# Eight-core decoder layer: attention heads in alternating pairs with two running sums and joint value products

## The chip, the cores and the metric

The kernel runs on the 8 cores of one Trainium2 chip. Each core takes one prompt of 2048 tokens (with 16 meta tokens ahead of it) and four of the 32 samples; weights are read by every core, and no core waits for another. The time is device microseconds of the slowest core. Each core has TensorE (PE, with its weight loads shown as PEld), VectorE (DVE), ScalarE (ACT), GpSimd (POOL) and SyncE (SP, which starts transfers); each runs its own list of instructions in order and waits on semaphores.

## What is computed

One layer of a hybrid decoder: a projection into q, k, v, a short gated convolution and merge gates; stick-breaking attention with 8 heads of 64; a gated merge, an output projection and a residual; then RMSNorm, SwiGLU, and a last RMSNorm. The part that matters here is the attention of the prompt:

```python
z = einsum('bqhd,bkhd->bhqk', q, k) * HEAD_DIM ** -0.5 + bias[h]
mask = (s_idx < q_pos) & (s_idx >= k_lo)
log_beta = log_sigmoid(z)
log_1m = where(mask, log_sigmoid(-z), 0.0)
suffix = cumsum(log_1m, axis=3, reverse=True) - log_1m
w = where(mask, exp(log_beta + suffix), 0.0)
o = einsum('bhqk,bkhd->bqhd', w, v)
```

A weight needs the sum of log(1 - beta) over all later keys. With sp = ln(1 + exp(z)), log_beta + suffix is z minus the sum of sp over this key and all later ones, so a sweep over the keys from the last to the first carries one running sum of sp for each head and query.

## The kernel before

**Steps.** The prompt's queries go in four blocks c of 512. For each block and head, the keys are swept in steps of two 128-key tiles, from the last pair of the diagonal to the first keys; `steps` lists (c, h, i), where i is the upper tile. A block has 8 heads of 2(c + 1) steps, then one meta step in which the 16 meta keys of all eight heads are done together: 17, 33, 49 and 65 steps, 164 in all. A head's first step works on the last 256 queries only. Before the change all steps of one head follow each other.

**What a step does.** TensorE writes the scores of step s (keys by queries, 128 x 2 x 512, one PSUM bank for each key tile, two such pairs in turn) by two 64-row matmuls (`att_z`, L909) and adds the mask on diagonal tiles (L912, L913). ScalarE computes e = exp(z + bias) (`att_exp1`, L1011) and sp = ln(1 + e) (`att_ln`, L1023). On the same banks TensorE adds minus the running sum over all later keys, summed over partitions by a matrix of -1 (`att_ones`, L932, not in a head's first step), and minus the sum inside the two tiles by a triangular matrix (`att_tri`, L944 and L945). ScalarE takes exp of that into w_t (`att_exp3`, L1037), and TensorE multiplies it with v into one half of PSUM bank 4: 64 output channels on partitions 0 to 63 for an even head, 64 to 127 for an odd one (`att_av`, L968; L965 clears the half in a first step). VectorE keeps the running sum S_t (`att_sum`: L1136 adds the two tiles of sp, L1138 adds them to S_t, L1146 casts S_t to bf16 into `sum_tile`; in a first step L1133 and L1134 take the place of the first two). When a head is done, VectorE copies its 64 rows out (`odrain`, L1387). e_t, sp_t, w_t and Sb have two buffers each, by the parity of the step.

**The order.** One list, `order`, is written at build time, and each engine walks it and picks its own items. Around step s it holds: sum s, one item of the samples' scores, tri s, exp1 s+1, exp3 s, a few fill matmuls, z s+2, ln s+1, ones s+1, av s, the head's drain if s is its last step, and a sample item of another kind if one is due.

**What fills the steps.** `give` spreads matmuls of other work over the steps (`rate`): the k, v, q projections of the next block (L812, L818, L821, drained by VectorE L1211, L1221, L1229 and cast by GpSimd) in blocks 0 and 1, the gated merge of an earlier block in blocks 2 and 3 (G and H at L849, output O at L852, four sigmoids on ScalarE at L1080 each merge). The samples' work runs beside it: an item "K" of each step is a gather of cached keys started by GpSimd (L1398), a product on GpSimd (L1461, which waits for the cast L1146 of the step that holds the item) and a reduction on VectorE (L1151). 16 of the 128 such items are done ahead of the attention. Then come items "V": four matmuls (L837) with gathered cached values, from the later part of block 3 on.

**Around it.** Block 0 begins at 244 us of the span, blocks 1, 2 and 3 at 309, 455 and 717 us, and the last meta step ends at 1062 us. Ahead of them stand norms and the first projections; behind them the last merge, the SwiGLU halves (L871, L876), and the rest of the samples. SBUF is cut by hand into regions; ATT holds the attention's tiles, and the later tiles aT and the down weights wd_h lie over regions that are free by then.

The build function holds the layout, the steps, the order and each engine's program.

Of the kernel before, what the change touches and what calls it, by code (L numbers as in the profile page):

```python
# [65 lines left out]
def build_program(cache_rows=NPHYS * 64):  # L66
# [36 lines left out]
    with contextlib.ExitStack() as es:  # L103
# [7 lines left out]
        def bank_b16(i, a):  # L111
# [11 lines left out]
        OF = top.sub(8 * K)  # L123
        ATT = top.sub(29 * K)
        HTR = top.sub(34 * K)
# [13 lines left out]
            for nm in ("ident16", "ustr", "sel", "gmix", "gffn", "sbb", "sbbm", "cw", "scT"))  # L139
# [51 lines left out]
        w_t = [ATT.take([128, 2, 512], BF16) for _ in range(2)]  # L191
        S_t = ATT.take([128, 512])
        pair_t = ATT.take([128, 512], BF16)
# [30 lines left out]


        FA = Region(arena, FF.cur, ATT.end)
        FH = Region(arena, HTR.start, HTR.end)
        FY = Region(arena, YCR.start, OTR.start + 4 * K)
        FO = Region(arena, OTR.start + 4 * K, end)
        aT = ([FA.take([128, HC], BF16) for _ in range(9)] + [FH.take([128, HC], BF16) for _ in range(3)]  # L230
              + [FY.take([128, HC], BF16)] + [FO.take([128, HC], BF16) for _ in range(3)])
        early = len(aT)
        assert FH.cur <= HTR.start + 8 * K and FY.cur <= YCR.start + 4 * K and FO.cur <= OTR.end
        wd_h = [r.take([128, NF // 2, D], BF16) for r in (FH, FO)]
        aT += [FH.take([128, HC], BF16) for _ in range(2)] + [FY.take([128, HC], BF16) for _ in range(4)]
        assert len(aT) == NF
        xrl = [Region(arena, DEC.start + 4 * K * i, DEC.end).take([128, D]) for i in range(4)]


        steps = []  # L240
        for c in range(4):
            for h in range(8):
                for i in range(4 * c + 3, 0, -2):
                    steps.append((c, h, i))
            steps.append((c, 8, -1))
# [200 lines left out]
        for s in range(NS):  # L446
            c = steps[s][0]
            if s == starts[c]:
                if c == 0:
                    fill += proj(1)  # L450
                elif c == 1:
                    fill += proj(2) + [e for e in proj(3) if e[1] != "q"]
                elif c == 2:
                    fill += [("g", "q", 3, n) for n in range(4)]
                    fill += [("i", "wo")] + [("i", "wm", 0, n) for n in range(3)] + merge(0)
                else:
                    fill += merge(1) + merge(2)
            emit("sum", s)
            if dec and dec[0][0] == "K":
                k_slot[dec[0]] = s  # L460
                sample_item(dec.pop(0))
            emit("tri", s)
            if s + 1 < NS:
                emit("exp1", s + 1)
            emit("exp3", s)
            give(rate(starts[c + 1] - 3 - s), True)
            if c < 2 and s + 2 == starts[c + 1]:
                give(10 ** 6, False)
            if s + 2 < NS:
                emit("z", s + 2)  # L470
            if s + 1 < NS:
                emit("ln", s + 1)
                emit("ones", s + 1)
            emit("av", s)
            if is_meta(s):
                for hq in range(4):
                    whole("MV", c, hq)
            elif last(s):
                emit("odrain", s)
            if dec and dec[0][0] != "K":  # L480
                sample_item(dec.pop(0))
# [238 lines left out]
        def sum_tile(s):  # L720
            c, h, i = steps[s]
            return Sfin[h] if last(s) else Sb[s % 2]

# [8 lines left out]
        def pe_program(pe):  # L732
# [185 lines left out]
            def att_ones(s):  # L918
# [4 lines left out]
                pe.wait_ge(e_made, s + 1)  # L923
                pe.wait_ge(Sb_made, number["sum", s - 1])
                if is_meta(s):
# [3 lines left out]
                else:  # L929
                    tu = 256 if second(s) else 0  # L930
                    for a in range(2):
                        pe.matmul(Z[:, a, tu:512], nones_b, sum_tile(s - 1)[:, tu:512], start=False, stop=True,  # L932
                                  skip_group_check=True)


            def att_tri(s):
# [10 lines left out]
                ins.then_inc(tri_done, 1)  # L947

            def att_av(s):
                c, h, i = steps[s]  # L950
                if is_meta(s):
                    return
                hq, p0 = head(s)
                t0 = cols(s)
                O = PB[4][p0:p0 + 64, :]
                if first(s):
                    g = 8 * c + h
                    if g == 0:
                        pe.wait_ge(*drained(*att_before[4]))
                        pe.wait_ge(vb_made, number["vcast", (3,)])  # L960
                    elif h == 0:
# [13 lines left out]
            for it in order:  # L975
# [5 lines left out]
                elif kd == "ones":  # L981
                    att_ones(it[1])
                elif kd == "tri":
                    att_tri(it[1])
                elif kd == "av":
                    att_av(it[1])
                elif kd == "part3":
                    pe.wait_ge(wt_made, NS)
                    pe.wait_ge(oF_made, 32)

# [124 lines left out]
        def dve_program(dve):  # L1115
# [8 lines left out]
            def att_sum(s):  # L1124
                if is_meta(s):
                    return
                sp = sp_t[s % 2]
                n = number["sum", s]
# [3 lines left out]
                if first(s):  # L1132
                    dve.memset(S_t[:, 0:256], 0.0)  # L1133
                    dve.tensor_tensor(S_t[:, 256:512], sp[:, 0, 256:512], sp[:, 1, 256:512], ALU.add).then_inc(S_made, 1)  # L1134
                else:
                    dve.tensor_tensor(pair_t, sp[:, 0, :], sp[:, 1, :], ALU.add).then_inc(pair_made, 1)  # L1136
                    dve.wait_ge(pair_made, n - 1 - (8 * steps[s][0] + steps[s][1]))
                    dve.tensor_tensor(S_t, S_t, pair_t, ALU.add).then_inc(S_made, 1)  # L1138
                if last(s):
# [43 lines left out]
            def drain(key):  # L1183
# [106 lines left out]
                elif kd == "MV":  # L1290
                    c, hq = key[1:]
                    dve.wait_ge(oF_made, 8 * c + 2 * hq + 2)
                    if c == 3 and hq == 0:
# [64 lines left out]
            for it in order:  # L1358
# [390 lines left out]
```

## Time and profile before

| | |
|---|---|
| Time, median of 3 runs | 1778.53 us (1778.1 to 1792.03) |
| The profiled execution | 1778.78 us |
| Its span, slowest core (core 6) | 1777.0 us; other cores from 1750.8 us |
| TensorE busy | 1423.8 us, 80% |
| VectorE busy | 947.7 us, 53% |
| ScalarE busy | 693.8 us, 39% |
| GpSimd busy | 691.0 us, 39% |
| Granted TensorE clock, mean of core 6 | 0.916 |

A row of the timeline gives start, duration, engine, line, operation and shapes, and in brackets the idle time of the engine just ahead of it with what ended it. Durations of matmuls overlap, since a matmul starts before the one ahead has left the array; the distance of two starts says what one costs. A row of waits says which line waited for which, the total in us, the number of waits and the longest. A row of windows gives each engine's busy time in a stretch with the number of instructions, the granted clock as a share of 2.4 GHz, the mean busy share of the DMA engines and GB/s.

### The profile page before, as it was taken

To read this page: it belongs to the slowest core of one execution; us is meant where nothing else is said; L and a number is where in the kernel's file an instruction comes from. 1 tells how busy PE (TensorE), PEld (TensorE's weight loads), DVE (VectorE), ACT (ScalarE), POOL (GpSimd) and SP (SyncE) were. 2 spreads that over 40 slices of the span, in tenths; PEclk is the share of its full clock that TensorE was granted. 3 is DMA by queue.
4 is the path that set the end of the run, shared out by engine and by line. 5 is a ranking of instruction groups with operands and counts; after the bars stand their busy time and mean duration, and the time that the engine had idled before them with its cause. 6 is when DMAs were issued, how large, how long until landed. Compare 5 with 4: busy or idle time off the path is not lost.

```text
span 1777.0 us, 23058 instructions; the slowest of 8 cores (1750.8 to 1777.0 us)
## 1 busy us (share of the span) xinstructions
PE 1423.8 (80%) x6844; PEld 566.6 (32%) x6844; DVE 947.7 (53%) x1521; ACT 693.8 (39%) x839; POOL 691.0 (39%) x536
## 2 busy tenths in 40 slices
PE   2587488887657878796999895689929889999998
PEld 1243233222212222232332232334303334444443
DVE  4478559899648879776555554522202235211122
ACT  1121035666537767676566774210101122211111
POOL 1129648888237877776344401131303300000000
PEclk9698789999979989998999998899959899999999
DMA  9424634444175665565999726557998844343221
GB/s 178 127 66 136 143 102 150 151 145 161 42 165 131 159 160 185 184 156 122 190 179 147 124 91 147 113 92 155 180 171 135 139 108 144 94 74 72 46 95 60
DMA packets 67436, 231.88 MB, mean 130 GB/s; under 512 B 8486, under 2 KB 8742, under 8 KB 62710
## 3 DMA queue, kind: packets, MB, share of 16 engines
q0 software_dynamic: 46224, 164.35, 44.8%
q1 hardware_dynamic: 21094, 66.07, 11.4%
q8 instruction: 60, 0.98, 0.2%
q14 instruction: 58, 0.48, 0.1%
HBM read 299.14 MB, written 28.45 MB: 184 GB/s over the span
## 4 chain that ended last, share of the span: by engine, by line
PE 54%; DVE 13%; DMA 13%; issue 10%; ACT 5%; POOL 2%; SPq 1%; DVEq 0%; ACTq 0%; POOLq 0%
PE ps L871 16%; PE ps L876 9%; DMA arena<-cache_v,arena 6%; PE ps L849 6%; PE ps L826 4%; DVE arena L1136 3%; DMA arena<-x 3%; PE ps L944 3%; PE ps L968 2%; PE ps L852 2%; PE ps L837 2%; PE ps L932 2%; DVE arena L1138 2%; PE ps L909 2%; DMA arena<-w_m 2%
## 5 line engine op out<-in xcount | busy, mean ns | idle before, releaser
L1461 POOL TENSOR_TENSOR arena<-arena 128x1024 f32<-128x1024 f32 x128 | 301.7, 2357 | 121.2 <-DVE arena L1146 74.6
L871 PE MATMUL ps<-arena 128*128 128x512 bf16 (+1 forms) x1760 | 328.8, 344 | 0.0
L1037 ACT ACTIVATE arena<-ps,arena 128x1024 bf16<-128x1024 f32 (+1 forms) x160 | 164.3, 1027 | 181.1 <-PE ps L945 178.1
L849 PE MATMUL ps<-arena 128*128 128x512 bf16 x768 | 200.4, 408 | 34.3 <-DMA arena<-w_m 31.6
L1398 POOL DMA_INDIRECT arena<-cache_v,arena x128 | 131.4, 1027 | 207.2 <-PE ps L837 176.0
L871 PEld LDWEIGHTS ps<-arena 128*128 128x128 bf16 x1760 | 148.4, 99 | 180.5 <-issue 24.6
L1011 ACT ACTIVATE arena<-ps,arena 128x1024 f32<-128x1024 f32 (+1 forms) x160 | 164.2, 1027 | 103.9 <-PE ps L913 63.1
L1103 ACT ACTIVATE arena<-ps 128x512 f32<-128x512 f32 (+1 forms) x110 | 56.3, 512 | 364.8 <-PE ps L871 336.1
L1334 DVE TENSOR_TENSOR arena<-ps,arena 128x512 bf16<-128x512 f32 (+1 forms) x110 | 62.5, 584 | 255.1 <-PE ps L871 254.1
L876 PE MATMUL ps<-arena 128*128 128x512 bf16 (+1 forms) x748 | 163.2, 379 | 0.0
L1151 DVE TENSOR_REDUCE arena<-arena 128x16 f32<-128x1024 f32 x128 | 155.2, 1213 | 13.2 <-POOL arena L1461 13.1
L995 ACT ACTIVATE arena<-arena 128x1024 bf16<-128x1024 f32 (+2 forms) x51 | 53.8, 1055 | 258.1 <-DVE arena L1343 109.5
L1023 ACT ACTIVATE arena<-arena 128x1024 bf16<-128x1024 f32 (+1 forms) x160 | 154.2, 964 | 0.2
L1499 POOL DMA_DIRECT2D arena<-w_gu x22 | 12.1, 549 | 345.4 <-PE ps L871 282.0
L1398 POOL DMA_INDIRECT arena<-cache_k,arena x128 | 131.1, 1024 | 24.0 <-issue 11.2
L1136 DVE TENSOR_TENSOR arena<-arena 128x512 bf16<-128x512 bf16 x128 | 121.3, 948 | 17.0 <-ACT arena L1023 16.7
L849 PEld LDWEIGHTS ps<-arena 128*128 128x128 bf16 x768 | 78.7, 104 | 134.9 <-issue 61.2
L944 PE MATMUL ps<-arena 128*128 128x512 bf16 (+1 forms) x320 | 93.8, 376 | 34.0 <-ACT arena L1023 34.0
L837 PE MATMUL ps<-arena 128*16 128x512 bf16 x256 | 70.4, 399 | 55.2 <-DMA arena<-cache_v,arena 50.7
L826 PE MATMUL ps<-arena 128*128 128x512 bf16 (+1 forms) x480 | 97.2, 361 | 18.2 <-DVE arena L1193 10.9
L909 PE MATMUL ps<-arena 64*128 64x512 bf16 (+1 forms) x320 | 90.7, 364 | 22.6 <-ACT arena L1037 15.8
L932 PE MATMUL ps<-arena 128*128 128x512 bf16 (+1 forms) x256 | 71.9, 363 | 41.9 <-DVE arena L1146 40.1
(144 smaller groups left out, 1679.3 us busy)
## 6 DMA issues: line engine op xcount, KB each, us to landing
arena<-w_m POOLq DMA_DIRECT2D x32, 768.0 KB
arena<-w_gu POOLq DMA_DIRECT2D x22, 1024.0 KB, 8.2
arena<-x SPq DMA_DIRECT2D x32, 512.0 KB, 3.6
arena<-x1s SPq DMA_DIRECT2D x32, 512.0 KB, 6.3
x1s<-arena SPq DMA_DIRECT2D x16, 512.0 KB
y<-arena SPq DMA_DIRECT2D x16, 512.0 KB, 2.9
arena<-w_d POOLq DMA_DIRECT2D x2, 2816.0 KB, 41.9
kp<-arena SPq DMA_DIRECT2D x16, 256.0 KB
```

Source lines behind the costliest of these rows:

```text
L826: return pe.matmul(out[:, 0:512 if ci < 4 else NM + ND], w[:, n, nn * 128:(nn + 1) * 128], h_cols(ci, n), start=st, stop=sp_)
L849: return pe.matmul(out, w[:, off + n, :], rhs[:, n, :], start=st, stop=sp_)
L871: return pe.matmul(out[:, 0:nn], w[:, 0 if kd == "fg" else 1, n, (f % 2) * 128:(f % 2) * 128 + 128], h2[:, n, c0:c0 + nn], start=st, stop=sp_)
L876: return pe.matmul(out[0:rows, :], aT[n][:, tl * 128:tl * 128 + rows], wd_h[n // 11][:, n % 11, hf * 512:(hf + 1) * 512], start=st, stop=sp_)
L944: pe.matmul(Z[:, a, t0:512], ntri_b, sp[:, a, t0:512], start=False, stop=True, skip_group_check=True)
L1011: act.activation(e_t[s % 2][:, :, cols(s):512], pz(s)[:, :, cols(s):512], AF.Exp, bias=sbb[:, h:h + 1]).then_inc(e_made, 1)
L1023: act.activation(sp_t[s % 2][:, :, cols(s):512], e_t[s % 2][:, :, cols(s):512], AF.Ln, bias=1.0).then_inc(sp_made, 1)
L1037: act.activation(w_t[s % 2][:, :, cols(s):512], pz(s)[:, :, cols(s):512], AF.Exp, bias=sbb[:, h:h + 1]).then_inc(wt_made, 1)
L1136: dve.tensor_tensor(pair_t, sp[:, 0, :], sp[:, 1, :], ALU.add).then_inc(pair_made, 1)
L1151: dve.tensor_reduce(z_t[:, :, ch * TK:(ch + 1) * TK].rearrange("p h t -> p t h"), kch[j % 3].rearrange("p (t h d) -> p t h d", t=TK, h=8), ...
L1398: pool.indirect_dma_start(out=buf, out_offset=None, in_=src, in_offset=bass.IndirectOffsetOnAxis(ap=idxa[:, pr, ch:ch + 1], axis=0),).then ...
L1461: pool.tensor_tensor(k3, k3, qb_t.unsqueeze(1).broadcast_to([128, TK, 512]), ALU.mult).then_inc(k_multiplied, 1)
```

## The change

Heads go in pairs 2hp and 2hp + 1. Their steps alternate: upper tiles of the even head, the same tiles of the odd head, then the next tiles. There are two sums S_t and the cast goes to Sb[h % 2]; `att_ones(s)` takes the sum of step s - 2 (of s - 1 in a meta step). The cast of step s waits for tri s, where it waited for tri s - 1, because the matmuls that read the same buffer stand just ahead of tri s. `av` is issued in odd-head steps only, for both heads: four matmuls, even head's and odd head's in turn for each of the two tiles, and the clear is done for both halves together. The head drain copies both halves at once: 16 copies of 128 partitions for 32 of 64. ATT grows by 2 KB, and the aT tiles and the first half of the down weights move.

```diff
-        ATT = top.sub(29 * K)
+        ATT = top.sub(31 * K)
...
-        S_t = ATT.take([128, 512])
+        S_t = [ATT.take([128, 512]) for _ in range(2)]
...
-        FY = Region(arena, YCR.start, OTR.start + 4 * K)
-        FO = Region(arena, OTR.start + 4 * K, end)
-        aT = ([FA.take([128, HC], BF16) for _ in range(9)] + [FH.take([128, HC], BF16) for _ in range(3)]
-              + [FY.take([128, HC], BF16)] + [FO.take([128, HC], BF16) for _ in range(3)])
+        FO = Region(arena, YCR.start, end)
+        aT = [FA.take([128, HC], BF16) for _ in range(10)]
         early = len(aT)
         wd_h = [r.take([128, NF // 2, D], BF16) for r in (FH, FO)]
-        aT += [FH.take([128, HC], BF16) for _ in range(2)] + [FY.take([128, HC], BF16) for _ in range(4)]
+        aT += [FH.take([128, HC], BF16) for _ in range(5)] + [FO.take([128, HC], BF16) for _ in range(7)]
...
         for c in range(4):
-            for h in range(8):
+            for hp in range(4):
                 for i in range(4 * c + 3, 0, -2):
-                    steps.append((c, h, i))
+                    steps.append((c, 2 * hp, i))
+                    steps.append((c, 2 * hp + 1, i))
...
-            emit("av", s)
             if is_meta(s):
                 for hq in range(4):
                     whole("MV", c, hq)
-            elif last(s):
-                emit("odrain", s)
+            elif steps[s][1] % 2 == 1:
+                emit("av", s)
+                if last(s):
+                    emit("odrain", s)
...
-            return Sfin[h] if last(s) else Sb[s % 2]
+            return Sfin[h] if last(s) else Sb[h % 2]
...
-                pe.wait_ge(Sb_made, number["sum", s - 1])
+                pe.wait_ge(Sb_made, number["sum", s - (1 if is_meta(s) else 2)])
...
-                        pe.matmul(Z[:, a, tu:512], nones_b, sum_tile(s - 1)[:, tu:512], start=False, stop=True,
+                        pe.matmul(Z[:, a, tu:512], nones_b, sum_tile(s - 2)[:, tu:512], start=False, stop=True,
...
                     if g >= 2:
-                        pe.wait_ge(oF_made, g - 1)
-                    pe.matmul(O, zeros_b, cb[:, 0:512], start=True, stop=False)
+                        pe.wait_ge(oF_made, g // 2)
+                    for p0 in (0, 64):
+                        pe.matmul(PB[4][p0:p0 + 64, :], zeros_b, cb[:, 0:512], start=True, stop=False)
                 pe.wait_ge(wt_made, s + 1)
                 for a in range(2):
-                    ins = pe.matmul(O[:, t0:512], v_sb[:, i - a, h * 64:(h + 1) * 64], w_t[s % 2][:, a, t0:512], start=False,
-                                    stop=last(s) and a == 1)
-                ins.then_inc(av_done, 1)
+                    for r in (s - 1, s):
+                        hr, p0 = steps[r][1], head(r)[1]
+                        ins = pe.matmul(PB[4][p0:p0 + 64, t0:512], v_sb[:, i - a, hr * 64:(hr + 1) * 64],
+                                        w_t[r % 2][:, a, t0:512], start=False, stop=last(s) and a == 1)
+                        if a == 1:
+                            ins.then_inc(av_done, 1)
...
                 elif s >= 1:
-                    dve.wait_ge(tri_done, s)
+                    dve.wait_ge(tri_done, s + 1)
                 dve.wait_ge(S_made, n)
-                dve.tensor_copy(sum_tile(s), S_t).then_inc(Sb_made, 1)
+                dve.tensor_copy(sum_tile(s), S).then_inc(Sb_made, 1)
...
-                    dve.tensor_copy(oF[p0:p0 + 64, hq, :], PB[4][p0:p0 + 64, :]).then_inc(oF_made, 1)
+                    dve.tensor_copy(oF[:, hq, :], PB[4]).then_inc(oF_made, 1)
```

## Rows read from the trace of the kernel before

**Rows 1.** Windows of core 6 by stage: blocks 0, 1, 2, then block 3 in three.
```profile
244.00:309.00 65.00, 56.61 (x277) 22.29 (x278) 59.38 (x86) 39.48 (x48) 56.05 (x38) 0.95 0.46 147
309.00:455.00 146.00, 116.74 (x522) 40.92 (x522) 133.21 (x171) 91.83 (x99) 118.87 (x80) 0.96 0.45 145
455.00:717.00 262.00, 191.43 (x766) 62.39 (x765) 198.83 (x259) 163.08 (x162) 159.90 (x106) 0.90 0.56 149
717.00:846.00 129.00, 103.37 (x421) 35.20 (x420) 93.68 (x127) 87.36 (x82) 91.77 (x64) 0.93 0.59 145
846.00:1005.00 159.00, 147.97 (x619) 49.17 (x618) 83.79 (x154) 97.26 (x95) 74.28 (x69) 0.97 0.92 166
1005.00:1062.00 57.00, 52.37 (x219) 17.39 (x218) 32.02 (x65) 43.24 (x42) 5.18 (x6) 0.97 0.40 101
```
**Rows 2.** L932's waits: releaser with us, times (whole trace); then in block 2.
```profile
  DVE arena L1146: 40.1, 53
...
PE ps L932 <- DVE arena L1146: 13.5, 22, 1.5
```
**Rows 3.** Timeline in block 1: one cast and what waited for it.
```profile
340.65 0.88 DVE L1146 CAST arena<-arena 128x512 bf16<-128x512 f32 x1
...
341.67 0.59 PE L932 MATMUL ps<-arena 128*128 128x512 bf16 x2 [1.65 <-DVE arena L1146]
341.67 2.35 POOL L1461 TENSOR_TENSOR arena<-arena 128x1024 f32<-128x1024 f32 x1 [0.44 <-DVE arena L1146]
```
**Rows 4.** Timeline in block 2: one step, cut to the two loops.
```profile
702.89 2.36 POOL L1461 TENSOR_TENSOR arena<-arena 128x1024 f32<-128x1024 f32 x1 [0.63 <-DVE arena L1146]
...
704.39 1.15 DVE L1136 TENSOR_TENSOR arena<-arena 128x512 bf16<-128x512 bf16 x1
704.41 0.38 PE L945 MATMUL ps<-arena 128*128 128x512 bf16 x1
...
704.94 1.11 ACT L1037 ACTIVATE arena<-ps,arena 128x1024 bf16<-128x1024 f32 x1 [0.99 <-PE ps L945]
...
705.64 0.69 DVE L1138 TENSOR_TENSOR arena<-arena 128x512 f32<-128x512 f32 x1
...
706.43 0.43 DVE L1146 CAST arena<-arena 128x512 bf16<-128x512 f32 x1
...
709.05 1.11 ACT L1037 ACTIVATE arena<-ps,arena 128x1024 bf16<-128x1024 f32 x1 [1.00 <-PE ps L945]
```
**Rows 5.** Timeline of TensorE near the end of block 3: one step.
```profile
1046.53 0.61 PE L944 MATMUL ps<-arena 128*128 128x512 bf16 x2
1046.97 0.38 PE L945 MATMUL ps<-arena 128*128 128x512 bf16 x1
...
1049.33 0.61 PE L932 MATMUL ps<-arena 128*128 128x512 bf16 x2
1049.87 0.62 PE L968 MATMUL ps<-arena 128*64 128x512 bf16 x2
1050.42 0.61 PE L944 MATMUL ps<-arena 128*128 128x512 bf16 x2
```
**Rows 6.** Timeline in block 3 with sampled values: two steps' starts.
```profile
925.28 0.60 PE L944 MATMUL ps<-arena 128*128 128x512 bf16 x2
...
930.55 0.60 PE L944 MATMUL ps<-arena 128*128 128x512 bf16 x2
```
**Rows 7.** TensorE's wait for ScalarE in block 2; the head drain in block 1.
```profile
PE ps L944 <- ACT arena L1023: 13.8, 4, 3.7
...
L1387 DVE COPY arena<-ps 64x512 f32<-64x512 f32 x8 | 5.5, 683 | 3.1 <-PE ps L968 3.1
```
**Rows 8.** Timeline in block 3 ahead of 846 us: sum and L945.
```profile
759.50 0.69 DVE L1138 TENSOR_TENSOR arena<-arena 128x512 f32<-128x512 f32 x1
...
760.27 0.38 PE L945 MATMUL ps<-arena 128*128 128x512 bf16 x1
```
**Rows 9.** L1136 over the whole trace: shortest, median and longest in ns.
```profile
L1136 DVE TENSOR_TENSOR arena<-arena x128: 401/1012/2482, 248.8 to 1061.4; 128x512 bf16<-128x512 bf16 x128
```

More of the change, by code:

```diff
@@ L227, in build_program @@
         FH = Region(arena, HTR.start, HTR.end)
-        FY = Region(arena, YCR.start, OTR.start + 4 * K)
-        FO = Region(arena, OTR.start + 4 * K, end)
-        aT = ([FA.take([128, HC], BF16) for _ in range(9)] + [FH.take([128, HC], BF16) for _ in range(3)]
-              + [FY.take([128, HC], BF16)] + [FO.take([128, HC], BF16) for _ in range(3)])
+        FO = Region(arena, YCR.start, end)
+        aT = [FA.take([128, HC], BF16) for _ in range(10)]
         early = len(aT)
-        assert FH.cur <= HTR.start + 8 * K and FY.cur <= YCR.start + 4 * K and FO.cur <= OTR.end
         wd_h = [r.take([128, NF // 2, D], BF16) for r in (FH, FO)]
-        aT += [FH.take([128, HC], BF16) for _ in range(2)] + [FY.take([128, HC], BF16) for _ in range(4)]
+        aT += [FH.take([128, HC], BF16) for _ in range(5)] + [FO.take([128, HC], BF16) for _ in range(7)]
         assert len(aT) == NF
@@ L950, in att_av @@
                 c, h, i = steps[s]
-                if is_meta(s):
-                    return
-                hq, p0 = head(s)
                 t0 = cols(s)
-                O = PB[4][p0:p0 + 64, :]
+                g = 8 * c + h
                 if first(s):
-                    g = 8 * c + h
-                    if g == 0:
+                    if g == 1:
                         pe.wait_ge(*drained(*att_before[4]))
                         pe.wait_ge(vb_made, number["vcast", (3,)])
-                    elif h == 0:
+                    elif h == 1:
                         pe.wait_ge(vb_made, number["vcast", (4 * c + 3,)])
                     if g >= 2:
-                        pe.wait_ge(oF_made, g - 1)
-                    pe.matmul(O, zeros_b, cb[:, 0:512], start=True, stop=False)
+                        pe.wait_ge(oF_made, g // 2)
+                    for p0 in (0, 64):
+                        pe.matmul(PB[4][p0:p0 + 64, :], zeros_b, cb[:, 0:512], start=True, stop=False)
                 pe.wait_ge(wt_made, s + 1)
                 for a in range(2):
-                    ins = pe.matmul(O[:, t0:512], v_sb[:, i - a, h * 64:(h + 1) * 64], w_t[s % 2][:, a, t0:512], start=False,
-                                    stop=last(s) and a == 1)
-                ins.then_inc(av_done, 1)
+                    for r in (s - 1, s):
[4 more added lines that the diff above has]
+                            ins.then_inc(av_done, 1)
             pe.wait_ge(cb_land, 16)
@@ L988, in pe_program @@
                     pe.wait_ge(wt_made, NS)
-                    pe.wait_ge(oF_made, 32)
+                    pe.wait_ge(oF_made, 16)
         def act_program(act):
@@ L1126, in att_sum @@
                     return
-                sp = sp_t[s % 2]
+                sp, S = sp_t[s % 2], S_t[steps[s][1] % 2]
                 n = number["sum", s]
@@ L1132, in att_sum @@
                 if first(s):
-                    dve.memset(S_t[:, 0:256], 0.0)
-                    dve.tensor_tensor(S_t[:, 256:512], sp[:, 0, 256:512], sp[:, 1, 256:512], ALU.add).then_inc(S_made, 1)
+                    dve.memset(S[:, 0:256], 0.0)
+                    dve.tensor_tensor(S[:, 256:512], sp[:, 0, 256:512], sp[:, 1, 256:512], ALU.add).then_inc(S_made, 1)
                 else:
                     dve.tensor_tensor(pair_t, sp[:, 0, :], sp[:, 1, :], ALU.add).then_inc(pair_made, 1)
-                    dve.wait_ge(pair_made, n - 1 - (8 * steps[s][0] + steps[s][1]))
-                    dve.tensor_tensor(S_t, S_t, pair_t, ALU.add).then_inc(S_made, 1)
+                    dve.wait_ge(pair_made, n - 2 - (8 * steps[s][0] + steps[s][1] // 2 * 2))
+                    dve.tensor_tensor(S, S, pair_t, ALU.add).then_inc(S_made, 1)
                 if last(s):
@@ L1291, in drain @@
                     c, hq = key[1:]
-                    dve.wait_ge(oF_made, 8 * c + 2 * hq + 2)
+                    dve.wait_ge(oF_made, 4 * c + hq + 1)
                     if c == 3 and hq == 0:
```

## Prediction

> **What bounds the kernel now.** I read the page first. Its chain of waits says that TensorE holds about half of the end, but shares over 1777 us mix stages, so I cut the span where the attention's four query blocks begin. The timeline of the program's step lines gives 244, 309, 455 and 717 us for c = 0 to 3, and 1062 us for the last meta step; I cut the fourth block again where the products with the sampled values begin (846) and end (about 1005 to 1022). Only these 818 us run code that the change touches. Ahead of 244 us nothing changes, and after 1062 us only addresses do.
>
> The windows by stage [rows 1] show three regimes.
>
> (a) Blocks 0 to 2 (244 to 717). VectorE is the fullest engine in the first two: 59.4 of 65 us and 133.2 of 146 us. The list of waits shows TensorE's L932 (the running sum added to the next scores) waiting for VectorE's L1146 (the cast of the sum), 40.1 us in 53 waits over the whole trace, 13.5 us of it in block 2 and nearly all the rest ahead of that [rows 2]. One such wait is seen in [rows 3]: the cast ends at 341.53 and both L932 and GpSimd's product L1461 start 0.14 us later.
>
> (b) Block 3 up to 1005 us. TensorE is busy 103 of 129 us, then 148 of 159 us, and the L932 wait is nearly gone. With sampled values in it, a step lasts 930.55 - 925.28 = 5.27 us [rows 6], all of it matmuls. The DMA engines are at 0.92 there.
>
> (c) The end of block 3. A step is 1050.42 - 1046.53 = 3.89 us, TensorE without a gap [rows 5].
>
> **What sets a step in (a).** Two loops run side by side [rows 4]. TensorE and ScalarE: from one L1037 (704.94) to the next (709.05) is 4.11 us, through the scores, L932, the value products L968 and the L944/L945 products. VectorE and GpSimd: L1461 starts at 702.89 and takes 2.36 us (ends 705.25), L1136 is drawn out to 1.15 us and ends 0.29 us behind it, L1138 0.69 us, the cast 0.43 us with 0.1 us before each (ends 706.86), and 0.14 us later the next L1461 may go: 707.00, so 4.11 us again. The two are equal here. Each sum is needed one step later now, so every step lasts as long as the slower loop in that step. With two heads taking turns, L932 of step s+1 needs the sum of step s-1, and the two loops need be equal only over two steps.
>
> **The change part by part.**
>
> *The wait at L932.* Upper bound: all 40.1 us go [rows 2]; lower: nothing, as the VectorE/GpSimd loop keeps all its parts (L1461 still waits for the cast of its own slot). The better cap is VectorE's idle time in [rows 1]: 65 - 59.4 = 5.6 us in block 0 and 146 - 133.2 = 12.8 us in block 1. Block 2's idle 63 us is mostly a stall for a weight load and steps held by the sigmoid (TensorE waits 13.8 us in 4 waits for ScalarE's L1023, [rows 7]), so there I cap by the 13.5 us. I take half of each cap, since the slack is only one step: 3 + 6 + 6 = 15 us (0 to 32).
>
> *Drains of the head output.* 32 copies L1387 of 64 partitions become 16 of 128 partitions. In block 1 they are 8 x 0.68 = 5.5 us, with 3.1 us of waiting for L968 ahead [rows 7]; a copy of 128 partitions is taken at the same 0.68 us (an addition on 128 x 512 elements, L1138, takes 0.69 us in [rows 4]), so half goes: 4 x 0.68 = 2.7 us of VectorE in block 1, and the same in blocks 0 and 2. Much of it hides under the 2.36 us of L1461, when L1136 cannot proceed anyway. It counts as 0 beside the 15 us and is a reason for not taking less.
>
> *The value products.* Before, each step issues two 64-column matmuls. In [rows 5] two matmuls in one mode take 1046.97 - 1046.53 = 0.44 us, 0.22 us each; L932 takes 0.54 us before L968 and L968 0.55 us before L944, so each of these changes of array shape costs 0.10 to 0.11 us. An even step now has no L968: it loses 0.55 us and one change, 0.65 us. An odd step issues four, alternating between output partitions 0 to 63 and 64 to 127. If the two halves run at the same time they take the 0.55 us of two: 0.65 us a pair of steps saved. If they run one by one they take 4 x 0.22 + 0.11 = 0.99 us: 0.65 - 0.44 = 0.21 us a pair saved. No row of before has matmuls of different output halves side by side, so both ends stay. The worst bound is a matmul's whole duration for each, 4 x 0.38 us (L945's row) = 1.52 us, should each wait for the one before it to leave the array: 1.52 - 0.55 = 0.97 us more than the parallel case, a loss of 0.32 us a pair. I take the parallel one, since each half of the array has its own weights and its own output partitions, and nothing is shared but the queue. The Trainium skill (TensorE: Matmul & The Clock Gate, Part 3: Packing small matmuls) says that matmuls on different column groups run concurrently; no row here shows it. By its rule the sum is as taken, without it 0.21 us a pair holds.
>
> Where TensorE bounds: block 3 has 64 steps, 32 pairs, at most 20.8 us. Before 846 us 11 pairs give 7.2 us; four sigmoids hold some, I take 5. From 846 to 1005 us 16 pairs give 10.4 us, but the DMA share would go from 0.92 to 0.92 x 5.27 / 4.95 = 0.98; I take half, 5. After that 5 pairs give 3.3, taken as 3. Sum 13 us (one by one: 4 us). In blocks 0 to 2 TensorE has gaps and I count nothing for it.
>
> *Waits that are added.* The cast of sum s waits for L945 of step s, not of s-1. Queued behind it on VectorE are the reduction L1151 and the drains of the fill products, and L1461 on GpSimd waits for it too. In [rows 4] L945 ends at 704.79, the sum (L1138) at 706.33, so the wait is covered by 1.5 us: cost 0. In block 3 L1138 ends at 760.19 and L945 at 760.65 [rows 8], a delay of 0.46 us, in steps that TensorE bounds. Cost 0 where VectorE or TensorE bounds; the price without cover is a rival below. The products of an even step now wait in w_t until the odd step; the next writer of that buffer, L1037 of the following even step, already waits for matmuls that are queued behind them: 0. The first-step clears (L965) are 32 as before, and the output bank, drained once per pair, is needed again two steps later: 0. Two light first steps now come in a row instead of alternating with the heavy ones of the same head: the sums do not change. New addresses of the aT tiles and weights: the waits that guard them come in the same order, 0.
>
> Sum: 15 + 13 = 28 us. The profiled execution was 1778.8 us (span 1777.0), which is the median of 1778.5 us to 0.3 us. 1779 - 28 = 1751 us.
>
> **Rivals.**
>
> *The halves run one by one.* For it: no row shows overlap. Then 15 + 4 = 19 us, 1760 us.
>
> *The VectorE/GpSimd loop takes what the wait gave.* For it: VectorE at 91% in blocks 0 and 1, and 4.11 us for that loop alone in [rows 4]. Against it: steps of block 1 average 146/33 = 4.42 us, above either loop. Then blocks 0 to 2 give only some drains, 4 us, and block 3 its 13 (or 4): 17 us or 8 us, 1762 to 1771 us. L1136 at 1.15 us beside L1461 [rows 4], against its shortest of 0.40 us [rows 9], is the mark of it. The Trainium skill (SBUF — State Buffer, Who interferes with whom) has it that a VectorE instruction with two SBUF inputs and a GpSimd instruction that reads SBUF exclude each other; the trace agrees. By that rule alone, the change gives nothing while the L1461 items last.
>
> *Slower: the cast waits behind TensorE.* Once VectorE has slack it starts a sum as soon as L1023 ends and is ready to cast 0.40 + 0.10 + 0.69 = 1.2 us later [rows 4, 9], while in an odd step L945 can stand behind L932 and four L968: 0.54 + 0.99 + 0.66 = 2.2 us. That is 1.0 us late, and L1461 with it. It decides where L945 ends after L1138 in steps that VectorE/GpSimd bound; [rows 4] has it 1.5 us before. Were it so in 45 of the 59 pairs that carry L1461, 45 us would be lost against 28: 1796 us.
>
> *More than forecast.* The whole cap of the wait and 18 of 20.8 us: 32 + 18 = 50 at the most, 40 us as its middle, 1739 us.
>
> **How the numbers follow.** Forecast 0.47 (own range 1741 to 1762), one by one 0.22, loop takes it 0.15, slower 0.08, more 0.08. A measurement of this kernel tells about 1% (18 us) from no change, so faster is below 1761 us: 0.9 of the forecast, half of one by one, a fifth of the loop case, all of more: 0.42 + 0.11 + 0.03 + 0.08 = 0.64. Slower 0.08, within 1% 0.28. Range 1736 to 1776: it leaves out the slower case, the extreme of "more" and the bound of a loss per pair, together under 0.2.
>
> **What would show each step.** L932's wait for L1146 falls below 10 us. Windows: block 1 from 146 to about 140 us, block 2 from 262 to about 256, block 3 from 345 to about 332. Two L968 of different halves start within 0.05 us of each other, and an odd tail step stays at 3.9 us while an even one is 3.2 us. L1387 counts 16 at 0.68 us. Wrong would be: L1136 and L1146 longer in the mean with block 1 still at 146 us (loop case); L968 at 0.22 us spacing (one by one); L1146 waiting for L945 and L1461 for L1146 (slower case); or a DMA wait at L837 in block 3.

## The result and the profile after

| | before | changed |
|---|---|---|
| Median of the slowest core, 6 runs each | 1783.30 us (1778.10 to 1792.03) | 1751.87 us (1749.32 to 1758.57) |
| Ratio of the two | | 0.9831, 95% interval 0.9804 to 0.9858 |
| The profiled execution | 1778.78 us | 1758.57 us |
| Its span, slowest core | 1777.0 us | 1756.8 us |

The gain is about 1.7%. In some executions of most kernels the granted clock of half the chip or of all of it is lower and the time some per cent longer; times, ratios and profiles here are of the others. The first profiled execution of before was one of its shortest and that of the changed kernel its longest, so these two stand only 20 us apart. For the stages I therefore take the starts of the first L1037 and of the L1035 in each block's meta step on every core, and average over the eight cores; both kernels were profiled a second time in the last experiments:

| us, mean of 8 cores | ahead | block 0 | block 1 | block 2 | block 3 | rest |
|---|---|---|---|---|---|---|
| before | 241.0 | 69.5 | 144.4 | 262.3 | 348.4 | 699.3 |
| before, second profile | 239.9 | 68.6 | 144.8 | 266.1 | 350.8 | 699.3 |
| changed | 240.1 | 69.4 | 143.3 | 259.4 | 334.8 | 697.7 |
| changed, second profile | 240.1 | 69.2 | 143.3 | 260.5 | 336.3 | 695.3 |

Means of the pairs: block 0 +0.3 us, block 1 -1.3, block 2 -4.2, block 3 -14.1, rest -2.8, ahead -0.3: 22.5 us. The other 9 of the 31 us between the medians are not placed by these four traces.

The windows of the changed kernel's slowest core (core 0), cut at its own block starts, answer to [rows 1]:

```profile
241.00:311.00 70.00, 55.27 (x289) 21.71 (x288) 62.24 (x84) 41.06 (x50) 60.08 (x41) 0.93 0.45 145
311.00:454.00 143.00, 113.50 (x521) 40.19 (x521) 130.38 (x166) 92.47 (x99) 113.91 (x78) 0.90 0.44 143
454.00:716.00 262.00, 184.45 (x765) 61.15 (x765) 196.57 (x256) 163.28 (x163) 159.33 (x106) 0.84 0.59 151
716.00:842.00 126.00, 97.97 (x415) 34.53 (x416) 91.28 (x126) 85.14 (x81) 91.90 (x64) 0.88 0.62 148
842.00:999.00 157.00, 138.85 (x609) 45.76 (x610) 81.96 (x151) 97.02 (x93) 74.12 (x69) 0.97 0.95 166
999.00:1057.00 58.00, 52.20 (x236) 17.84 (x233) 34.04 (x67) 47.44 (x45) 5.67 (x6) 1.00 0.40 99
```

TensorE's busy time fell in all of them. VectorE's fell by only 2 to 3 us each in blocks 1, 2 and 3 (block 0's window is 5 us longer here than in [rows 1] and holds 2.9 us more), and blocks 0 and 1 are about as full on VectorE as they were, 89% and 91%.

The granted clock fell too. As means over the cores and both profiles of each kernel it went from 0.97 to 0.91 in block 1, from 0.88 to 0.85 in block 2 and from 0.95 to 0.93 in block 3. No run takes the price of this apart. In block 1 none is seen: the own products version below has 0.94 there and the same 143.3 us.

**Where the wait went.** The waits of L931, the running sum's products (L932 before), then of L926, the meta step's, and of ScalarE's L1023 in the changed kernel, against [rows 2]; last the wait of the triangular products for ScalarE, first before (L944), then changed (L943):

```profile
  DVE arena L1147: 8.2, 15
...
  DVE arena L1147: 14.4, 4
...
  DVE arena L1138: 21.7, 20
  DVE arena L1134: 4.7, 5
...
  ACT arena L1023: 34.0, 12
...
  ACT arena L1023: 54.3, 19
```

Of 40.1 us, 8.2 are left at the place of the change. But L1023 now waits 26.4 us for VectorE's additions of two steps ago, the sign that the sp tile may be overwritten, where it had no wait for VectorE before, and the four meta steps wait 14.4 us for the last cast of their block. Together 49 us: the wait moved to the next buffers and to the end of the block. TensorE meets the late L1023 in turn: its wait there grew from 34.0 to 54.3 us. The timeline in block 2, cut to VectorE, GpSimd and who waits for them, is the picture that answers to [rows 4]:

```profile
698.37 0.59 PE L931 MATMUL ps<-arena 128*128 128x512 bf16 x2 [0.69 <-DVE arena L1147]
698.37 2.36 POOL L1462 TENSOR_TENSOR arena<-arena 128x1024 f32<-128x1024 f32 x1 [0.63 <-DVE arena L1147]
...
699.87 1.15 DVE L1136 TENSOR_TENSOR arena<-arena 128x512 bf16<-128x512 bf16 x1
...
701.12 0.69 DVE L1138 TENSOR_TENSOR arena<-arena 128x512 f32<-128x512 f32 x1
...
701.90 1.06 ACT L1023 ACTIVATE arena<-arena 128x1024 bf16<-128x1024 f32 x1 [0.37 <-DVE arena L1138]
701.91 0.43 DVE L1147 CAST arena<-arena 128x512 bf16<-128x512 f32 x1
...
702.49 2.35 POOL L1462 TENSOR_TENSOR arena<-arena 128x1024 f32<-128x1024 f32 x1 [0.63 <-DVE arena L1147]
...
710.69 3.57 PE L926 MATMUL ps<-arena 128*128 128x512 bf16 x8 [4.51 <-DVE arena L1147]
```

From one product to the next is 702.49 - 698.37 = 4.12 us, as before. TensorE and ScalarE run ahead until two buffers are full and then take that pace. Some steps in block 2 alternate 3.2 and 3.9 us while the slack lasts, and the block's end pays it back: L926 waits 4.51 us, and its eight matmuls are 0.44 us apart (710.69 to 714.19 for the next line's start), twice the 0.22 us of [rows 5]. The windows of that wait and of the matmuls behind it:

```profile
706.50:710.60 4.10, 0.00 (x0) 0.00 (x0) 3.89 (x5) 0.71 (x2) 3.33 (x2) 0.82 0.79 220
710.70:714.10 3.40, 3.40 (x8) 0.98 (x8) 0.97 (x1) 0.00 (x0) 0.00 (x0) 0.50 1.02 261
```

TensorE does nothing for 4.1 us, and the granted clock is then 0.50, 1.2 GHz of 2.4, for all eight: a wait at the block's end costs the wait and some 1.7 us more (half of 3.5 us).

**The value products.** TensorE near the end of block 3, against [rows 5]:

```profile
1022.96 0.59 PE L943 MATMUL ps<-arena 128*128 128x512 bf16 x2
...
1026.29 0.62 PE L967 MATMUL ps<-arena 128*64 128x512 bf16 x4
1026.84 0.60 PE L943 MATMUL ps<-arena 128*128 128x512 bf16 x2
...
1030.09 0.59 PE L943 MATMUL ps<-arena 128*128 128x512 bf16 x2
```

Four matmuls take 1026.84 - 1026.29 = 0.55 us, exactly what two took. An odd step ends 1026.84 - 1022.96 = 3.88 us after the last even one, an even step is 1030.09 - 1026.84 = 3.25 us: 7.13 us a pair against 2 x 3.89. In a window of 0.15 us from 1026.25 the line has

```profile
L967 PEld LDWEIGHTS ps<-arena x4: 106/108/109, 1026.3 to 1026.3; 128*64 128x64 bf16 x4
L967 PE MATMUL ps<-arena x2: 403/403/403, 1026.3 to 1026.3; 128*64 128x512 bf16 x2
```

all four weight loads and two matmuls running; the other two start 0.2 us later.

### The profile page after: what moved, and what is told of

It reads as the page before. It is cut to its first block, busy times and chain, and to the rows that moved or that the text cites. A ratio compares the mean times of both kernels' runs of the same rounds, so it can differ in the third digit from the quotient of the medians.

```text
span 1756.8 us, 22931 instructions; the slowest of 8 cores (1733.6 to 1756.8 us)
## 1 busy us (share of the span) xinstructions
PE 1387.8 (79%) x6844; PEld 558.4 (32%) x6844; DVE 942.0 (54%) x1505; ACT 695.6 (40%) x839; POOL 689.7 (39%) x536
## 4 chain that ended last, share of the span: by engine, by line
PE 50%; DMA 15%; DVE 14%; issue 11%; ACT 5%; POOL 3%; SPq 1%; DVEq 1%; ACTq 0%; POOLq 0%
PE ps L870 16%; PE ps L875 9%; DMA arena<-cache_v,arena 8%; PE ps L848 5%; PE ps L825 4%; DVE arena L1136 4%; PE ps L851 3%; DVE arena L1138 2%; DMA arena<-x 2%; PE ps L943 2%; PE ps L836 2%; PE ps L908 2%; DMA arena<-w_m 2%; PE ps L931 1%; POOL arena L1399 1%
## 5 line engine op out<-in xcount | busy, mean ns | idle before, releaser
L1462 POOL TENSOR_TENSOR arena<-arena 128x1024 f32<-128x1024 f32 x128 | 301.6, 2356 | 123.6 <-DVE arena L1147 71.6
L870 PE MATMUL ps<-arena 128*128 128x512 bf16 (+1 forms) x1760 | 321.3, 339 | 0.0
L1399 POOL DMA_INDIRECT arena<-cache_v,arena x128 | 131.7, 1029 | 200.8 <-PE ps L836 170.4
L1037 ACT ACTIVATE arena<-ps,arena 128x1024 bf16<-128x1024 f32 (+1 forms) x160 | 164.4, 1027 | 115.1 <-PE ps L944 106.3
L1011 ACT ACTIVATE arena<-ps,arena 128x1024 f32<-128x1024 f32 (+1 forms) x160 | 163.8, 1024 | 105.2 <-PE ps L908 60.6
L1023 ACT ACTIVATE arena<-arena 128x1024 bf16<-128x1024 f32 (+1 forms) x160 | 154.4, 965 | 26.8 <-DVE arena L1138 21.7
L1152 DVE TENSOR_REDUCE arena<-arena 128x16 f32<-128x1024 f32 x128 | 155.2, 1213 | 16.0 <-POOL arena L1462 16.0
L875 PE MATMUL ps<-arena 128*128 128x512 bf16 (+1 forms) x748 | 163.2, 379 | 0.0
L943 PE MATMUL ps<-arena 128*128 128x512 bf16 (+1 forms) x320 | 95.7, 383 | 54.6 <-ACT arena L1023 54.3
L1399 POOL DMA_INDIRECT arena<-cache_k,arena x128 | 129.4, 1011 | 24.0 <-issue 12.4
L1136 DVE TENSOR_TENSOR arena<-arena 128x512 bf16<-128x512 bf16 x128 | 119.8, 936 | 17.2 <-ACT arena L1023 16.7
L825 PE MATMUL ps<-arena 128*128 128x512 bf16 (+1 forms) x480 | 95.3, 356 | 18.0 <-DVE arena L1194 10.6
L1283 DVE TENSOR_TENSOR arena<-ps,arena 16x512 f32<-16x512 f32 x62 | 42.1, 678 | 119.6 <-PE ps L836 119.6
```

The costliest lines, as they stand in the source:

```text
L825: return pe.matmul(out[:, 0:512 if ci < 4 else NM + ND], w[:, n, nn * 128:(nn + 1) * 128], h_cols(ci, n), start=st, stop=sp_)
L870: return pe.matmul(out[:, 0:nn], w[:, 0 if kd == "fg" else 1, n, (f % 2) * 128:(f % 2) * 128 + 128], h2[:, n, c0:c0 + nn], start=st, stop=sp_)
L875: return pe.matmul(out[0:rows, :], aT[n][:, tl * 128:tl * 128 + rows], wd_h[n // 11][:, n % 11, hf * 512:(hf + 1) * 512], start=st, stop=sp_)
L943: pe.matmul(Z[:, a, t0:512], ntri_b, sp[:, a, t0:512], start=False, stop=True, skip_group_check=True)
L1011: act.activation(e_t[s % 2][:, :, cols(s):512], pz(s)[:, :, cols(s):512], AF.Exp, bias=sbb[:, h:h + 1]).then_inc(e_made, 1)
L1023: act.activation(sp_t[s % 2][:, :, cols(s):512], e_t[s % 2][:, :, cols(s):512], AF.Ln, bias=1.0).then_inc(sp_made, 1)
```

## Experiments

Stage means over the eight cores, in the manner of the table above. "Short product" means that GpSimd's L1462 works on 32 of 1024 elements. The ratios of these rows hold another 15 to 18 us ahead of the attention, where 16 of the products stand.

| | block 0 | block 1 | block 2 | blocks 0 to 2 | block 3 | ratio to before |
|---|---|---|---|---|---|---|
| before, mean of two | 69.0 | 144.6 | 264.2 | 477.8 | 349.6 | 1 |
| changed, mean of two | 69.3 | 143.3 | 260.0 | 472.6 | 335.5 | 0.9831 |
| own products | 68.0 | 143.3 | 260.5 | 471.8 | 344.9 | none |
| head by head | 69.2 | 143.6 | 259.6 | 472.4 | 335.5 | 0.9906 |
| changed, short product | 58.1 | 117.2 | 238.7 | 414.0 | 336.6 | 0.9442 |
| before, short product | 61.9 | 123.2 | 249.1 | 434.2 | 348.2 | 0.9667 |
| own products, short product | 60.7 | 121.4 | 246.6 | 428.7 | 342.2 | 0.9560 |
| early cast | 69.1 | 143.4 | 258.2 | 470.7 | 333.9 | 0.9805 |
| changed, free product | 86.4 | 176.2 | 294.4 | 557.0 | 359.2 | 1.0461 |
| before, free product | 94.4 | 177.1 | 306.2 | 577.7 | 377.1 | 1.0706 |
| early cast, free product | 85.8 | 174.9 | 292.0 | 552.7 | 356.3 | 1.0389 |
| later keys | 60.1 | 142.4 | 262.3 | 464.8 | 343.5 | 0.9868 |

**Own products.** Each step issues its own head's two matmuls again:

```diff
-            elif steps[s][1] % 2 == 1:
+            else:
                 emit("av", s)
-                if last(s):
+                if last(s) and steps[s][1] % 2 == 1:
                     emit("odrain", s)
...
```

> Changed kernel, but each step issues its own head's two value products (order of heads, two sums, joint clear wait and joint drain kept). Theory 1 (the gain is the joint products on TensorE in block 3; blocks 0 to 2 are held by VectorE and GpSimd): block 3 goes back from about 335 us (mean over cores) to 345 to 348, blocks 0 to 2 stay within 1 us each, the whole 10 to 14 us slower than the changed kernel. Theory 2 (the gain is the slack of the two sums): all stages stay, the whole within 3 us of the changed kernel.

Block 3 went from 335.5 back to 344.9 us, blocks 0 to 2 hardly moved (472.6 and 471.8 us; block 0 is 1.3 us shorter). The mean span of the cores in the profiled execution is 1756.8 us, against 1744.7 changed and 1764.9 and 1769.6 before; only two times count (1767.69 and 1774.21 us), too few for a ratio. The joint products are 9.4 us of block 3; the other order, the second sum and the halved drains are 4.7 us there and 6.0 us in blocks 0 to 2. Theory 1 holds for the joint products and is a little too narrow: those three together are worth something. No run parts them. Twelve copies fewer of 0.69 us in blocks 0 to 2 alone are 8.3 us of VectorE's time, so the drains may be the larger part of the 6.0 us.

**Head by head.** The two loops of `att_av` change places, so that the four matmuls are even, even, odd, odd.

> Changed kernel, but the four value products are issued even, even, odd, odd instead of even, odd, even, odd. If matmuls of different output halves run side by side only when adjacent, the second and third still do and the four take 3 x 0.22 + 0.11 = 0.77 us instead of 0.55: 0.22 us a pair, 32 pairs in block 3: 5 to 7 us slower there. If the halves do not need to be adjacent (a queue sorts them out), nothing changes.

Block 3 is 335.5 us, the same. The four still take 0.55 us, from L967 to the next L943:

```profile
1037.17 0.62 PE L967 MATMUL ps<-arena 128*64 128x512 bf16 x4
1037.72 0.61 PE L943 MATMUL ps<-arena 128*128 128x512 bf16 x2
```

In the window of 1037.2 two matmuls run beside four loads, as in the other order, so issue order even, odd is not needed. The ratio, 0.9906 (0.9871 to 0.994), is higher than the changed kernel's, but the profiled stages show no place for it: the rest is 697.6 us and the part ahead 1.6 us longer. I leave the ratio unexplained and claim only the stages.

**Short product, on both orders.**

```diff
-                    pool.tensor_tensor(k3, k3, qb_t.unsqueeze(1).broadcast_to([128, TK, 512]),
+                    pool.tensor_tensor(k3[:, :, 0:16], k3[:, :, 0:16], qb_t[:, 0:16].unsqueeze(1).broadcast_to([128, TK, 16]),
```

> Changed kernel with GpSimd's product of the samples' keys (L1462, 2.36 us) cut to 32 of 1024 elements a row; the gathers and VectorE's reductions stay; the sampled attention's scores are left wrong by this. Theory 1 (the VectorE/GpSimd loop holds blocks 0 to 2): block 1 falls from 143 to 128 to 133 us, block 0 from 69 to 62 to 65, block 2 by 5 to 10. Rival (the loop is held by the new wait of the cast for the triangular products): under 3 us in each block.

> Kernel before with the same cut of GpSimd's product (the sampled attention's scores are left wrong by this). Theory 1: block 1 falls less than in the changed kernel, from 144 to 134 to 138 us, because each sum is still needed one step later; the distance of the two orders in blocks 0 to 2 grows from 4 us to 10 to 18 us. Rival (the slack of the second sum is worth nothing by itself): the distance stays at 4 us.

Block 1 of the changed kernel fell from 143.3 to 117.2 us, block 0 from 69.3 to 58.1 and block 2 by 21.3, all more than expected, and block 1 of the kernel before to 123.2 us, below the 134 to 138 expected. So it is GpSimd's product that holds these blocks. With it short, the two orders stand 20.2 us apart in blocks 0 to 2 (414.0 and 434.2) where they stood 5.2 apart: 15 us of what the change can give lie hidden there. In the trace of the changed order L1136 has its short form back (0.42 us in the median, 1.01 before the cut), and L931 has no wait for VectorE in the whole trace; in the order of before with the same cut L932 waits 4.8 us. One stretch of it:

```profile
347.45 0.41 DVE L1136 TENSOR_TENSOR arena<-arena 128x512 bf16<-128x512 bf16 x1
...
347.97 0.69 DVE L1138 TENSOR_TENSOR arena<-arena 128x512 f32<-128x512 f32 x1
348.13 0.59 PE L908 MATMUL ps<-arena 64*128 64x512 bf16 x2
348.65 0.39 PE L931 MATMUL ps<-arena 128*128 128x256 bf16 x2
```

**Own products with the short product.** Which half of the change gives the 20.2 us?

> Changed kernel with each step issuing its own head's value products, and GpSimd's product cut to 32 of 1024 elements a row (the sampled attention's scores are left wrong by this). It splits the 20 us by which the two orders differ in blocks 0 to 2 once that product is short. Theory 1 (the slack of the second sum gives them): blocks 0 to 2 stay within 4 us of 414 us in sum. Rival (the joint products on TensorE give them): blocks 0 to 2 go back to about 430 us, near the 434 us of the kernel before with the short product.

428.7 us, near the rival's 430. Theory 1 was wrong here: with the product short, the second sum, the order and the halved drains give 434.2 - 428.7 = 5.5 us, the joint value products 428.7 - 414.0 = 14.7 us. The former are worth 5 to 6 us in blocks 0 to 2 whether the product is long or short. In block 3 the same runs split otherwise than with the long product: 6.0 us (348.2 - 342.2) and 5.6 us for the joint products (342.2 - 336.6), against 4.7 and 9.4, so that split is good to some 4 us. The value products stand in the loop of TensorE and ScalarE ([rows 4]), and it is this loop's gain that VectorE and GpSimd hide.

**Early cast.** The cast of every second step of a head writes the head's Sfin tile, so it waits for older matmuls only:

```diff
-            return Sfin[h] if last(s) else Sb[h % 2]
+            return Sfin[h] if i % 4 == 1 else Sb[h % 2]
...
-                if last(s):
-                    if steps[s][0] >= 1:
-                        dve.wait_ge(tri_done, meta_step[steps[s][0] - 1] + 1)
-                elif s >= 1:
-                    dve.wait_ge(tri_done, s + 1)
+                if s >= 2:
+                    dve.wait_ge(tri_done, s - 1)
```

> Changed kernel, but the sum of each second step of a head goes to that head's Sfin tile instead of Sb, so that the cast waits for the triangular products of step s-2 instead of s. Theory 1 (that wait is covered by VectorE and GpSimd's own loop): no stage changes by more than 1 us, the whole by more than 4 us. Rival (the added wait eats the slack): blocks 0 to 2 fall by 5 us or more in sum.

Blocks 0 and 1 stay within 0.2 us, block 2 is 1.8 us shorter and block 3 1.6 us, just over the 1 us expected, as far apart as two profiles of one kernel are. The waits agree: in the changed kernel L1147 waited for L944 6.1 us in block 2 and 3.9 us in block 3, in neither of the first two. In this version 0.5 us of that wait is left in the whole trace. Ratio 0.9805 (0.9756 to 0.9855), which holds the changed kernel's 0.9831: the wait that the change adds costs next to nothing, and this version is not shown to be better.

**Free product.** GpSimd's product no longer waits for the cast:

```diff
-                    if it in k_slot and not is_meta(k_slot[it]):
-
-                        pool.wait_ge(Sb_made, number["sum", k_slot[it]])
```

> Changed kernel, GpSimd's product no longer waits for the cast of its step. Nothing on TensorE waits for that cast at once any more. Theory 1: the step of the VectorE/GpSimd loop is then the sum of what excludes each other, 2.36 + 0.40 + 0.69 + 0.43 us = 3.9 us, without the 0.14 us handover and part of the gaps: 2 to 6 us less in block 1, 0 to 10 in all three. Rival: L1136 and the cast are pushed behind the product at a worse moment and blocks 0 to 2 get longer by 5 us or more.

> Kernel before, GpSimd's product no longer waits for the cast of its step. The cast is needed at once there, and the product now holds it up: 5 to 20 us slower than the kernel before in blocks 0 to 2. If the urgency of the cast is not what set those blocks: the same as in the changed kernel without this wait.

> Changed kernel with both: the early cast and the free product. Theory 1: as with the free product alone, within 3 us. If the two waits hide each other: 5 us or more faster than either alone.

All three are much slower; blocks 0 to 2 of the changed kernel go from 472.6 to 557.0 us. Neither my 0 to 10 us gain nor the 3.9 us loop came, and the kernel before lost far more than the 5 to 20 us expected. Rows of the changed order in block 1, VectorE and GpSimd alone (L1399 starts the gather of the next keys, L1427 is a cast on GpSimd):

```profile
361.40 0.99 POOL L1399 DMA_INDIRECT arena<-cache_k,arena  x1 [2.19 <-DVE arena L1152]
362.23 2.83 DVE L1147 CAST arena<-arena 128x512 bf16<-128x512 f32 x1
362.40 2.36 POOL L1459 TENSOR_TENSOR arena<-arena 128x1024 f32<-128x1024 f32 x1
364.98 1.21 DVE L1152 TENSOR_REDUCE arena<-arena 128x16 f32<-128x1024 f32 x1
...
367.96 0.62 POOL L1427 CAST arena<-arena 128x512 bf16<-128x512 f32 x1
368.01 3.17 DVE L1147 CAST arena<-arena 128x512 bf16<-128x512 f32 x1
368.54 2.34 POOL L1459 TENSOR_TENSOR arena<-arena 128x1024 f32<-128x1024 f32 x1
```

GpSimd goes from the gather or its own cast straight into the product. The cast on VectorE, which starts while GpSimd is at work, is held until the product is over: it lasts 2.83 to 3.17 us instead of 0.43. The reduction L1152 and the drains, which run beside a product without a loss, come after it. The wait on the cast was what put the 1.9 us of reduction and drain under the 2.36 us of the product. The loss is 99.9 us in blocks 0 to 2 in the order of before (577.7 - 477.8) and 84.4 us in the changed one, so the rival of the first run holds in both orders; 4.3 us of it come back with the early cast, between the two cases expected.

**Later keys.** `if dec and dec[0][0] == "K":` gets `s >= 9 and` ahead of it.

> Changed kernel; the samples' items begin 9 steps later (GpSimd's first product in the attention at step 9), so that block 0 has 9 steps without it and block 3 has 9 more of its TensorE-bound steps with items. Theory 1: each step without the product goes at the TensorE/ScalarE pace, block 0 falls by about 9 of its 11 us of gain with the short product, 5 to 8 us; block 3 gains or loses under 3 us. Rival (block 0 is held by something else): no change.

Block 0 fell from 69.3 to 60.1 us, 9.2 us for 9 steps without the product. Block 3 rose from 335.5 to 343.5 us, block 2 by 2.3 us, and little is left. I expected block 3 to take the items for nothing. The traces show what it pays (means of the cores, distances of L1037): the sampled values' matmuls begin 9 steps later too and now end 12 us ahead of the block's end instead of 41 us. Its last ten steps take 50 us instead of 35, and three steps at the start of these matmuls 22 us instead of 16, since the first of them wait for the gather of the values (5.4, 6.4 and 7.8 us on cores 0, 2 and 4); the nine steps ahead of them take 44 us instead of 57. Moving the steps' work thus costs 2 us, and the late start 6. Ratio 0.9868 (0.9822 to 0.9913): no version here is shown to beat the changed kernel.

**The two kernels once more.**

> The kernel before once more, for a second profiled execution: the means over cores of its other runs on this chip lie at 1766 to 1774 us, that of the first profiled one at 1765. If the first profiled run was a short one, blocks 0 to 2 or the part after the attention are some us longer here; if not, the stages repeat within 1 us.

> The changed kernel once more, for a second profiled execution beside the second one of before: blocks 0, 1, 2 and 3 within 2 us of 69, 143, 259 and 335 us, the ratio to before between 0.980 and 0.986.

Block 2 of before is 3.8 us longer than in its first profile and block 3 2.4 us, the rest within 1.1 us: the first was a short one. The ratio of before to itself is 0.9982 (0.9953 to 1.0011). All blocks of the changed kernel repeat within 1.5 us. Two times (1754.7 and 1762.1 us) are too few for a new ratio of the changed kernel.

## Why the prediction was right, and where its steps were not

1751 us was forecast and 1751.87 us measured. The parts of the sum are not as good as the sum.

- *The wait at L932, 15 us in blocks 0 to 2 (3 + 6 + 6): wrong, too large.* Measured -0.3, 1.3 and 4.2 us, 5.2 us in sum. The two own products runs give all of it to the second sum, the order and the halved drains together, so what the removed wait gave by itself is 5 to 6 us at most. The forecast that L932's wait falls below 10 us came true (8.2 us), and it says little, since the time went to L1023 and to the meta step. The step that failed is "I take half of each cap" (with 6 for half of 13.5, too). VectorE's idle time is a cap for a loop that has no waits of its own; here GpSimd's product and L1136, L1138 and the cast follow each other in a ring of 4.1 us, and VectorE being idle between is part of the ring. This is the rival "the loop takes what the wait gave": it said 4 us here, and stage by stage it is the case that came, at a chance of 0.15. Its sign came only in part: block 1 stayed near 144 us, but L1136 is shorter there in the mean (1.39 before, 1.22 us), the cast about the same (0.60 and 0.62), and L1134 longer. The Trainium skill (SBUF — State Buffer, Who interferes with whom) has a VectorE instruction with two SBUF inputs and a GpSimd instruction that reads SBUF exclude each other, and the trace agrees: L1136 takes 1.15 us beside the product and 0.41 us with the product short. By that rule alone the change was to give nothing there; 5.2 us came.
- *Value products, 13 us in block 3: block right, share too large.* Block 3 gave 14.1 us, 9.4 of them by the joint products and 4.7 by the order, the second sum and the halved drains, which I had counted as 0 there (good to some 4 us, as the runs with the short product split it 5.6 and 6.0). Taking half between 846 and 1005 us was warranted: the DMA share there rose from 0.92 to 0.95, and TensorE's wait for the gathered values in block 3, named as a sign of being wrong, grew from 0.9 to 4.9 us (means over the cores and both profiles). In the tail a pair saves 7.78 - 7.13 = 0.65 us, the number forecast, so the halves do run side by side. The rule of the Trainium skill (TensorE: Matmul & The Clock Gate, Part 3: Packing small matmuls) that matmuls on different column groups run concurrently agrees with this: four in 0.55 us.
- *In blocks 0 to 2 "TensorE has gaps and I count nothing": right for this kernel, for the wrong reason.* TensorE's work is in its loop with ScalarE all the same; 14.7 us appear once the product is short.
- *The added wait of the cast, 0: right.* 10 us of waits in blocks 2 and 3 stand in the trace, and taking them away moves the blocks by 1.8 and 1.6 us. The slower rival did not come.
- *Drains, 0: not measured alone, and perhaps not 0.* 16 copies of 128 partitions take 0.69 us each, as taken. VectorE waits 17.6 us ahead of them, 20.2 us before.
- *Windows.* Forecast for blocks 1, 2 and 3: 140, 256 and 332 us; on the mean of the cores 143.3, 260.0 and 335.5 us.
- *The median.* The sum was made against an execution of 1778.8 us; six runs of before have a median of 1783.3. 22.5 us placed in the stages and 4.5 us of this base, against 31.4 us between the medians, so the hit on 1751 is partly chance. The stages that the sum was made for gave 5.2 + 14.1 = 19.3 us where it had 28; 3.1 us lie ahead of and behind the attention, where it had 0, and 8.9 us in no stage.

## What to carry to other kernels

A wait that ends last at one place is not yet the bound: before pricing its removal, follow the engine that is waited for and see whether its own ring (here the cast, GpSimd's product, the additions, the cast) has the same period as the step; if it has, the wait will show up at the next buffer. To see what such a ring hides, cut its longest piece short on both versions and compare the differences, and split the change in the same way. A wait between VectorE and GpSimd can be what keeps two excluding instructions apart, so an idle time of GpSimd ahead of it is not free to take.

## What was not expected of the hardware

- Four 64-column matmuls for two output halves take 0.55 us in either order, with all four weight loads inside the first 0.14 us and two matmuls running from the start, also when the second of a half is issued ahead of the first of the other.
- Two light first steps in a row are not free: L1134, a 256-column addition of 0.36 us in block 1 before, is 1.05 us in the mean in the changed kernel, since the second of a pair meets the product of the first. It is 8.4 us of VectorE's time against 2.8. Its row in the changed kernel's groups:

```profile
L1134 DVE TENSOR_TENSOR arena<-arena 128x256 f32<-128x256 bf16 x8 | 8.4, 1052 | 0.0
```

- A cast can be held by a product that starts behind it (362.23 and 362.40 above), but only where GpSimd was already at work. In the three free product traces, all cores, 353 casts of the sum start less than 0.43 us ahead of a product. Ahead of 79 of them GpSimd had been idle for 0.05 us or more: all 79 take 0.43 us, and a product that starts right behind such a cast takes up to 2.64 us instead of 2.36. Of the other 274, which start while GpSimd's instruction ahead of the product runs or within 0.02 us of its end, 244 last over 2.6 us and end 0.3 us behind the product. So the one that starts first does run through, and GpSimd's instructions that follow each other without a gap hold VectorE, in most of these cases, as one would.
